# Three small reorderings around norms in a fused decoder layer: tile 7's scale and tile 6's copy, the memory squares, and the records of the last quarter row

**Profile.** One profiled execution on the slowest core, in us unless ns is written; L12 is line 12 of the kernel. 1 busy time (PEld: TensorE's weight loads), 2 busy tenths in 40 slices (PEclk: granted clock), 3 DMA queues, 4 the chain that ended last, 5 costly groups with the idle time before them and its releaser, 6 DMA issues.

```text
span 925.5 us, 15452 instructions; the slowest of 8 cores (924.7 to 925.5 us)
## 1 busy us (share of the span) xinstructions
PE 906.8 (98%) x5193; PEld 464.0 (50%) x5193; DVE 388.2 (42%) x645; ACT 305.3 (33%) x538; POOL 264.4 (29%) x285
## 2 busy tenths in 40 slices
PE   7999999999999999999999999999999999999996
PEld 3556564445555555544555445554445544455442
DVE  4796673332422222349332443124432244322676
ACT  4447847854222222224343002330013300133233
POOL 3243325342533334424343002330013300133111
PEclk9999999999999999999999999999999999999998
DMA  8974577050961222195710505005040050410233
GB/s 183 241 159 141 108 139 138 2 75 18 231 106 28 46 47 46 42 252 104 128 33 1 91 0 91 1 2 91 1 78 15 1 92 1 65 28 1 92 142 154
DMA packets 34778, 74.39 MB, mean 80 GB/s; under 512 B 19966, under 2 KB 20989, under 8 KB 31246
## 3 DMA queue, kind: packets, MB, share of 16 engines
q0 software_dynamic: 6480, 37.75, 24.3%
q1 hardware_dynamic: 27932, 35.37, 12.9%
q10 hardware_dynamic: 290, 0.30, 0.1%
HBM read 94.49 MB, written 10.22 MB: 113 GB/s over the span
## 4 chain that ended last, share of the span: by engine, by line
PE 95%; ACT 1%; DVE 1%; DMA 1%; issue 1%; POOL 0%; POOLq 0%; SPq 0%; DVEq 0%; ACTq 0%
PE bank L352 94%; PE bank L355 1%; DMA X<-x 1%; ACT L358 1%; ACT X L358 0%; DVE X L370 0%; DVE hT L370 0%; DVE X L367 0%; POOL hT L361 0%; POOL stats L361 0%; POOLq L128 0%; ACT hT L374 0%; DVE stats L367 0%; DVE X L361 0%; DVE hT L376 0%
## 5 line engine op out<-in xcount | busy, mean ns | idle before, releaser
L352 PE MATMUL bank<-hT,slot 128*128 128x436 bf16 (+3 forms) x2480 | 466.5, 347 | 2.5 <-ACT X L358 1.1
L352 PEld LDWEIGHTS bank<-hT,slot 128*128 128x128 bf16 x2480 | 239.0, 98 | 215.0 <-issue 5.4
L352 PE MATMUL bank<-slot,CR 128*128 128x512 bf16 (+1 forms) x1384 | 296.3, 377 | 0.0
L358 ACT ACTIVATE fA<-bank 128x436 f32<-128x436 f32 (+2 forms) x215 | 115.3, 545 | 325.7 <-PE bank L352 309.4
L352 PEld LDWEIGHTS bank<-slot,CR 128*128 128x128 bf16 x1384 | 135.4, 98 | 159.8
L370 DVE SCALAR_TENSOR_TENSOR X<-bank,stats,X 128x512 f32<-128x512 f32 (+1 forms) x137 | 102.3, 746 | 118.9 <-PE bank L352 117.8
L358 ACT ACTIVATE fW<-bank 128x436 f32<-128x436 f32 (+2 forms) x103 | 54.8, 534 | 166.6 <-PE bank L352 163.6
L361 POOL TENSOR_TENSOR CR<-fA 128x436 bf16<-128x436 f32 (+1 forms) x69 | 67.6, 981 | 107.2 <-ACT fA L358 103.3
L361 DVE TENSOR_TENSOR CR<-fA 128x436 bf16<-128x436 f32 (+1 forms) x51 | 32.8, 647 | 115.7 <-ACT fA L358 115.7
L361 DVE TENSOR_TENSOR fA<-bank,fA 128x436 f32<-128x436 f32 (+1 forms) x77 | 42.8, 604 | 81.7 <-PE bank L352 81.7
L159 POOL DMA_DIRECT2D slot<-wpk x33 | 18.7, 566 | 173.8 <-PE bank L352 168.4
(11 more groups left out here) (99 smaller groups left out, 475.0 us busy)
## 6 DMA issues: line engine op xcount, KB each, us to landing
slot<-wpk POOLq DMA_DIRECT2D x27, 1024.0 KB, 12.1
X<-x SPq DMA_DIRECT2D x30, 512.0 KB, 10.8
y<-hT SPq DMA_DIRECT2D x16, 512.0 KB, 2.6
slot<-wpk POOLq DMA_DIRECT2D x6, 512.0 KB, 12.6
X<-x POOLq DMA_DIRECT2D x4, 512.0 KB, 19.0
CR<-ck POOLq DMA_DIRECT2D x4, 512.0 KB, 10.1
CR<-cv POOLq DMA_DIRECT2D x4, 512.0 KB, 13.1
CR<-mem SPq DMA_DIRECT2D x2, 512.0 KB, 9.8
```

The source lines that it names most:

```text
L352: s.op("pe", lambda e: e.matmul(out, lhsT=lhsT, rhs=rhs, start=start, stop=stop), R_, W_)
L358: s.op("act", lambda e: e.activation(out=out, in_=in_, func=func, **kw), R_, W_)
```

**Old kernel.**

| what | before |
|---|---|
| time, median of 3 runs (lowest to highest) | 928.0 us (927.99 to 928.49) |
| profiled execution: time, span of its slowest core | 928.31 us, 925.5 us |
| PE busy in that span | 906.8 us (98%) |
| DVE, ACT, POOL busy | 388.2, 305.3, 264.4 us |
| granted TensorE clock, mean of each core | 0.996 to 0.998 |
| chain that ended last | PE 95%, ACT, DVE, DMA and issue 1% each |

**Reference program.**

```python
def rmsnorm(x, g):
    y = x * lax.rsqrt(jnp.mean(x * x, axis=-1, keepdims=True) + EPS)
    return y * g

h = rmsnorm(x, g_mix)
u, v, p, q, gate_logits = split(h @ w_in)
vhat = layernorm(gelu(v), g_v, b_v)
a = chunk_spatial_gate(gelu(u), vhat, w_s, b_s) @ w_out_a
b = multiscale_pool(pool_prev, p, ...) @ w_out_b
k, v_mem = split(rmsnorm(mem, g_mem) @ w_kv)      # 256 memory rows
c = memory_attend(q, k, v_mem) @ w_out_c
g_a, g_b, g_c = split(sigmoid(gate_logits))
x = x + (g_a * a + g_b * b + g_c * c) @ w_o
x = x + square(relu(rmsnorm(x, g_ffn) @ w_up)) @ w_down
y = rmsnorm(x, g_final)
```

**Patch.** Three places are edited.

1. `N(7)`, the DVE scale of tile 7, moves from behind `P(4)` to the end of the group of calls inside `vmm(0)`, so ahead of the layer norm statistics of tile 4 and of P(4)'s subtraction on DVE. The copy of tile 6's transposition goes from DVE to ACT, ahead of the gelu of tile 5.
2. The two squares of the memory tiles (`norm_a([100, 101])`, ACT) and their `norm_b` move behind the transposition and copy of tile 11. `P(10)` and `P(11)` are recorded earlier, ahead of `Q(2)`; `norm_c(100)` now stands behind `P(10)` and `norm_c(101)` behind `P(11)`.
3. The last quarter of tile 16's row has a buffer record of its own (`xq_b`), as have its sum of squares (`sq_b`) and the sum of the other parts (`sp_b`).

```diff
         vmm, vfin, vout, vpart = V(BT[1])
-        vmm(0, lambda: (T(5), N(6), norm_b(*n7), setup_ops(0)))
+        vmm(0, lambda: (T(5), N(6), norm_b(*n7), setup_ops(0), N(7)))
         P(4)
-        N(7)
-        vmm(1, lambda: T(6))
+        vmm(1, lambda: T(6, "act"))
         P(5)
         T(7)
...
         MIX(1, 3, *us[3])
-        mst = norm_a([100, 101])
-        norm_b(*mst)
...
         P(8)
         T(11, "act")
+        mst = norm_a([100, 101])
+        norm_b(*mst)
         P(9)
+        P(10)
         norm_c(100, gm, gm_b)
-        P(10)
+        P(11)
+        norm_c(101, gm, gm_b)
         Q(2)
-        norm_c(101, gm, gm_b)
-        P(11)
         trans(100, hmT, hmT_b, 0, "act")
...
                     lo, hi = n * 512 + a, n * 512 + b
-                    STT(xt[:, lo:hi], bk[:, 0:b - a], stats[:, r2c + t:r2c + t + 1], xt[:, lo:hi], ALU.mult, ALU.add, [bk_b, r2_b, X_b[t][n]], [X_b[t][n]])
+                    xb = xq_b if b - a < 512 and a else X_b[t][n]
+                    STT(xt[:, lo:hi], bk[:, 0:b - a], stats[:, r2c + t:r2c + t + 1], xt[:, lo:hi], ALU.mult, ALU.add, [bk_b, r2_b, xb], [xb])
                     if last:
                         i = 0 if n == 0 else 1 + a // 256
                         if i == 2:
                             s.op("dve", lambda e: e.tensor_scalar(out=stats[:, c + 3:c + 4], in0=stats[:, c:c + 1], scalar1=stats[:, c + 1:c + 2],
-                                                                  scalar2=EPS * 1024, op0=ALU.add, op1=ALU.add), [sb_], [sb_])
-                        ACT(jnk[:, lo:hi], xt[:, lo:hi], AF.Square, [X_b[t][n]], [jnk_b, sb_], accum_out=stats[:, c + i:c + i + 1])
+                                                                  scalar2=EPS * 1024, op0=ALU.add, op1=ALU.add), [sb_], [sp_b])
+                        ACT(jnk[:, lo:hi], xt[:, lo:hi], AF.Square, [xb], [jnk_b, sq_b if i == 2 else sb_], accum_out=stats[:, c + i:c + i + 1])
...
             F3h(t - 1, 0)
-            TS("dve", stats[:, c + 4:c + 5], stats[:, c + 2:c + 3], stats[:, c + 3:c + 4], 1.0 / 1024, ALU.add, ALU.mult, [sb_], [sb_])
+            TS("dve", stats[:, c + 4:c + 5], stats[:, c + 2:c + 3], stats[:, c + 3:c + 4], 1.0 / 1024, ALU.add, ALU.mult, [sq_b, sp_b], [sp_b])
             F3h(t - 1, 1)
-            TT("pool", stats[:, c + 5:c + 6], stats[:, c + 4:c + 5], nhalf[:, 0:1], ALU.pow, [sb_, nhalf_b], [sb_])
+            TT("pool", stats[:, c + 5:c + 6], stats[:, c + 4:c + 5], nhalf[:, 0:1], ALU.pow, [sp_b, nhalf_b], [sq_b])
...
-            STT(yt[:, 512:1024], Xt(t)[:, 512:1024], r, gb[:, 512:1024], ALU.mult, ALU.mult, [X_b[t][1], sb_, gb_b], [yl_b])
-            ACT(yt[:, 0:512], yt[:, 0:512], AF.Identity, [sb_, yh_b], [yh_b], scale=r)
+            STT(yt[:, 512:1024], Xt(t)[:, 512:1024], r, gb[:, 512:1024], ALU.mult, ALU.mult, [X_b[t][1], xq_b, sq_b, gb_b], [yl_b])
+            ACT(yt[:, 0:512], yt[:, 0:512], AF.Identity, [sq_b, yh_b], [yh_b], scale=r)
...
+        xq_b, sq_b, sp_b = s.buf("xq"), s.buf("sq"), s.buf("sp")
```

**Predicted.** The prediction took PE to bound the kernel, busy for 98% of the span. Its terms, 0.7 + 0.84 + 0.6 = 2.1 us, nearly all on the path, led to 925.9 us, with a range of 925.2 to 927.0.

**Effect.** New time over old: 0.9979, so close to no change.

Measured together, 22 runs each, the changed kernel took 926.41 us (median) and the kernel before 928.49 us; the ratio is 0.9979, with a 95% interval of 0.9972 to 0.9986, which is 1.3 to 2.6 us. The profiled execution took 926.33 us, its slowest core spanned 924.2 us (925.5 before), PE was busy for 98% of it as before, and the granted clock of the cores is 0.996 to 0.998 in both.

A forecast was written before the change was run, and what follows sets the result against it.

The forecast's parts named there:

- What bounds the kernel: Whole kernel: PE bounds it, busy for 98% of the span, and PE is 95% of the chain that ended last.
- Memory squares: Tile 11's copy, behind the memory squares on ACT: it can end near 72.2, so all 0.84 us of PE's wait goes.
- the memory transposition: Behind Q(2): first memory scale ends near 77.0, PE is busy until about 77.4, so it should just be in time.
- The feared stretch of the copies and subtractions: P(9)'s and P(10)'s, before the first memory scale: busy POOL stretches them, costing PE about 3 us, giving 928.9 us.
- Tile 7: Tile 7's transposition: its scale, begun ahead of the statistics, ends near 46.33, so PE starts near 46.6, 0.7 us earlier.
- Tile 6's copy on ACT: Near 46.4 on ACT: the copy is in time for the matmuls behind it.
- The tail: Behind PE's last matmul: last quarter's addition starts near 916.6, joint sum 0.6 us earlier; power, scales and stores follow.

**Why the prediction was right, and where two of its terms were too large.**

The change made the kernel faster by 0.2% (926.41 us beside 928.49, ratio 0.9979, interval 0.9972 to 0.9986); whether it is more or less than 0.2% the interval leaves open. The main cause is the wait that ended at tile 11's copy: before, ACT did two memory squares ahead of that copy, and PE, which needs the copy for the projection Q(2), stood idle for 0.84 us by the listing. With the copy first, the stretch from the set-up product (a small matmul behind the third V projection of the second block of tiles) to KV (the projection of the memory rows) shrank from 34.51 to 33.64 us, and with this part of the change alone it shrank to the same 33.64. Tile 7's part adds 0.50 us and the tail 0.39 us, each measured at the same size when it stood alone. The 832 us between KV and the last quarters did not change (831.66 and 831.65 us), so nothing was given back.

- **What bounds the kernel.** It was said that PE bounds it and that a wait of PE taken away is time won. This held for both waits: each part's gain went through to the end of the span.
- **Memory squares, 0.84 us forecast, 0.87 measured.** The cause was right; that the sizes agree so closely is in part luck. The 0.84 us is idle time as the listing has it, counted from a modelled end of the matmuls before. By the starts of PE's own operations the wait cost 1.00 us. And the memory transposition, which was forecast to be just in time (its scale done near 77.0, PE busy until about 77.4), was late: PE was through with Q(2) at 73.41 + 3.45 = 76.86, and the transposition started at 77.00, 0.15 us behind the end of its scale, on all eight cores. 1.00 - 0.14 is the 0.86 or 0.87 us that were won. With the squares moved and the memory scales and P projections left in the old order, the second memory scale stood behind two casts on DVE, PE waited 0.39 us for it, and KV came 34.20 us behind the set-up product; a later wait went away for it, so the move alone kept 0.73 of the 0.87 us. The feared stretch of the copies and subtractions between squares and scale did not come: the subtractions took 0.41 to 0.42 us each. What did change there helped: the two-column DVE operation on the sums of the memory squares took 1.16 us before (72.42), beside a POOL multiplication that ended at 73.56, and 0.17 us at its new place (74.46), where POOL was free.
- **Tile 7, 0.7 us forecast, 0.50 measured.** The step that failed is the length of the scale: it was taken to be 1.28 us at its new place too. Right behind the mask product (the DVE multiplication of the set-up weights, which POOL then casts) it ran beside POOL's cast and took 1.54 us; that 0.26 us is the whole difference in the transposition's start. With the scale put ahead of the mask product it took 1.28 us, the power ahead of it 0.55 in place of 0.86, and the listing showed no wait of PE for tile 7 any more (by PE's starts 0.3 us of it was left). The Trainium skill, page "SBUF — State Buffer", section "Who interferes with whom", states that a VectorE instruction with two SBUF inputs contends with a GpSimd instruction that reads SBUF; the trace agrees for both pairs of DVE (VectorE) and POOL (GpSimd), scale beside cast and mask product beside power, though the scale lost only 0.26 us to a cast that it overlapped by 0.46 us (45.47 to 45.93), so it was not blocked for all of that time.
- **Tile 6's copy on ACT, said to be in time.** Right, and needed: with the copy left on DVE, PE waited 1.19 us for it and the kernel took 929.85 us beside 928.18.
- **The tail, 0.6 us forecast, 0.39 measured.** The forecast moved the joint sum (the DVE operation that adds the fourth quarter's squares to the other parts) by 0.58 us and let power, scales and stores follow. Measured from the third quarter's addition, the joint sum moved from 918.65 - 915.70 = 2.95 us to 917.22 - 914.72 = 2.50, by 0.45: the half scale of tile 15, which stands ahead of it, began 0.24 us behind the sum over the first three quarters, where it had begun 0.12 us behind it before (917.68 to 917.80). The step from joint sum to power grew from 0.35 to 0.41 us. And the order of the joint sum was not the last limit: put ahead of the half scale it brought the power 0.24 us forward, but DVE then stood idle for 0.46 us ahead of the joint sum, where it had stood idle for 0.51 us ahead of its last half scale. It ended its three half scales 4.70 us behind the addition in both kernels, and the span ended 4.76 us behind that in both.

The forecast time, 925.9 us, was worked out from 928.0, the median of three runs. In the larger set the kernel before stood at 928.49, so the forecast difference of 2.1 us and the measured 2.08 agree better than their causes: the traces bear out 1.77 us, 0.4 us less than the forecast sum, and the other 0.3 us of the measured difference can't be told from the spread of the cores' starts.

**What to carry to other kernels.**

A wait of the bounding engine can be priced to one or two tenths of a microsecond from the order of the queues (0.84, 0.7 and 0.6 us forecast, 0.87, 0.50 and 0.39 measured), but the operation that is moved has to be priced beside its new neighbours: look at what POOL does while DVE works on two SBUF operands. Price the wait by the starts of the bounding engine's own operations: the listing of idle time gave 0.84 us where 1.00 was lost, and nothing where 0.14 was. When work is moved to the front of one queue, follow what it pushes back; here one copy had to go to another engine in the same step, or the move would have cost more than it brought. For changes of a tenth of a per cent, compare stretches between two starts on the same core, not the times of the runs.

**What the runs showed that had not been expected.**

- A one-column power on POOL took 0.86 us beside a DVE product of two SBUF operands and 0.55 us without it, and a DVE scale 1.54 us beside a POOL cast and 1.28 us without it.
- A delay of PE can be paid back in large part further on: with the squares alone moved, PE reached the projection of the memory rows 0.56 us later than in the whole change (34.20 and 33.64 us behind the set-up product), and 0.4 us of that came back because a later copy by DVE was then in time (831.25 and 831.65 us for the rest, up to the last quarters).
- Stretches of the same program agreed between the eight cores within 0.1 us, with few exceptions, while the spans of the changed kernel's cores differed by 2.0 us (922.2 to 924.2), nearly all of it from before 44 us (the mask product started between 42.3 and 44.3).
